# Sync engine of a decoder-block kernel: the loads of weight pieces issued ahead of the four transposes of the tokens

### Which function is being tuned?

```python
def reference(x, ...):                       # x: (16, 2048, 1024) float32
    h = _rmsnorm(x, g_mix_pre)
    proj = h @ w_in + b_in                   # pool inputs, q, k, v, gates
    y_pool = _multiscale_pool(u_pool, ...)   # windows 2, 4, 8, 16
    y_attn = _sliding_window_sink_attention(q, k, v, sinks)
    merged = g_pool * (y_pool @ w_branch_pool) + g_attn * (y_attn @ w_branch_attn)
    x = x + _rmsnorm(merged @ w_out, g_mix_post)

    h2 = _rmsnorm(x, g_mlp_pre)
    ff = square(relu(h2 @ w_up)) @ w_down    # w_up: 1024 x 4096, w_down: 4096 x 1024
    return x + _rmsnorm(ff, g_mlp_post)
```

### What was edited?

In the loop over the tiles of the first pass, SyncE issues a tile's first load of pieces before it waits for the end of the up products of the tile before and before it issues the four transposes. The stores, and the second load of tiles 3 and 5, stay where they are. The loads, the stores and the transposes themselves are not altered.

```diff
         for t in range(NT):
+            if t in STAGE_UP:
+                stage_load(STAGE_UP[t])
+            elif t in STAGE_DOWN:
+                stage_load(STAGE_DOWN[t])
             if t >= 1:
                 sp.wait_ge(*ge(*up_done(0, t - 1, 3)))
                 load_h2T(*((0, t + 1) if t < LAST else (1, 0)))
             if t in STAGE_UP:
-                stage_load(STAGE_UP[t])
                 stage_store(STAGE_UP[t])
-            if t in STAGE_DOWN:
                 stage_load(STAGE_DOWN[t])
             if t == LAST:
```

### What did one profiled run look like?

One profiled execution on the slowest core, in us unless ns is written; L12 is line 12 of the kernel. 1 busy time (PEld: TensorE's weight loads), 2 busy tenths in 40 slices (PEclk: granted clock), 3 DMA queues, 4 the chain that ended last, 5 costly groups with the idle time before them and its releaser, 6 DMA issues.

```text
span 1545.2 us, 30824 instructions; the slowest of 8 cores (1534.1 to 1545.2 us)
## 1 busy us (share of the span) xinstructions
PE 1460.0 (94%) x9008; PEld 826.2 (53%) x9008; DVE 1066.9 (69%) x1841; ACT 687.1 (44%) x1578; POOL 647.7 (42%) x827
## 2 busy tenths in 40 slices
PE   4889999999999999999999899999999999999996
PEld 2444444444444444444656646665677556755672
DVE  4666757677676757635677667677767777777777
ACT  3665545445454535435324324423445345534552
POOL 3856767767676757421112101211223234323432
PEclk9999999999999999999999999999999999999999
DMA  8865888787787846355515543462993765577455
GB/s 207 163 140 114 231 131 228 130 211 137 195 154 177 158 113 156 116 152 169 160 49 133 123 150 97 123 194 98 282 260 61 131 109 88 87 129 153 72 90 124
DMA packets 179105, 223.94 MB, mean 145 GB/s; under 512 B 119296, under 2 KB 122368, under 8 KB 178048
## 3 DMA queue, kind: packets, MB, share of 16 engines
q1 hardware_dynamic: 167632, 163.75, 39.3%
q0 software_dynamic: 11024, 58.20, 24.2%
q10 hardware_dynamic: 288, 0.01, 0.0%
HBM read 141.18 MB, written 98.30 MB: 155 GB/s over the span
## 4 chain that ended last, share of the span: by engine, by line
PE 75%; DVE 8%; issue 5%; DMA 5%; ACT 2%; SPq 2%; POOL 2%; DVEq 0%; ACTq 0%; POOLq 0%
PE pb L757 11%; PE pa L772 6%; PE pa L914 6%; PE ps L878 6%; PE pa L878 5%; PE pb L914 4%; PE ps L914 4%; PE pb L878 4%; PE pt L878 3%; PE pb L662 3%; PE pa L786 3%; PE pa L787 3%; PE ps L692 3%; PE pt L914 2%; DMA xres<-x 2%
## 5 line engine op out<-in xcount | busy, mean ns | idle before, releaser
L1843 POOL TENSOR_TENSOR act<-rl 128x512 bf16<-128x512 f32 x60 | 64.5, 1074 | 393.0 <-ACT rl L1184 393.0
L757 PE MATMUL pb<-hT,wmix 128*128 128x512 bf16 x960 | 225.0, 380 | 0.7 <-ACT wmix L1038 0.5
L757 PEld LDWEIGHTS pb<-hT,wmix 128*128 128x128 bf16 x960 | 87.4, 98 | 102.8 <-issue 12.6
L1025 ACT ACTIVATE prob<-ps,att 128x129 f32<-128x129 f32 x256 | 90.7, 367 | 96.2 <-DVE att L1326 90.6
L1826 POOL TENSOR_TENSOR merged<-gt 128x512 bf16<-128x512 f32 x58 | 75.8, 1307 | 66.0 <-DVE gt L1347 65.8
L1429 DVE TENSOR_TENSOR sx<-act 128x512 bf16<-128x512 bf16 x180 | 69.5, 421 | 49.1 <-ACT act L1196 43.9
L1761 POOL TENSOR_SCALAR stats<-stats 128x1 f32<-128x1 f32 x126 | 35.7, 283 | 148.9 <-ACT gt L1047 62.1
L914 PE MATMUL ps<-wdn,act 128*128 128x512 bf16 x360 | 85.0, 379 | 7.8 <-ACT act L1196 7.5
L1764 POOL TENSOR_TENSOR stats<-stats,mhalf 128x1 f32<-128x1 f32 x126 | 83.3, 661 | 18.7
L1347 DVE SCALAR_TENSOR_TENSOR gt<-gt,pa 128x512 f32<-128x512 f32 x116 | 74.8, 678 | 22.6 <-PE pa L772 22.6
L1819 POOL TENSOR_TENSOR pn<-prob,att 128x512 bf16<-128x512 f32 x64 | 72.6, 1134 | 37.6 <-DVE att L1339 37.6
(11 more groups left out here) (288 smaller groups left out, 3481.2 us busy)
## 6 DMA issues: line engine op xcount, KB each, us to landing
xres<-x SPq DMA_DIRECT2D x34, 512.0 KB, 5.2
xin<-x SPq DMA_DIRECT2D x30, 512.0 KB, 6.4
y<-xres SPq DMA_DIRECT2D x30, 512.0 KB, 4.3
h_d<-h2b SPq DMA_DIRECT2D x32, 256.0 KB, 2.7
s_wup<-w_up POOLq DMA_DIRECT2D x16, 512.0 KB, 8.3
s_wdn<-w_down POOLq DMA_DIRECT2D x16, 512.0 KB, 8.4
ff_d<-ff_even SPq DMA_DIRECT2D x8, 1024.0 KB, 4.2
ff_d<-ff_odd SPq DMA_DIRECT2D x8, 1024.0 KB, 7.9
```

Source lines behind the costliest of these rows:

```text
L757: m = pe.matmul(bank[f], lhsT=wmix[:, fo, c0:c0 + 128], rhs=hT[:, t % 3, k, :], start=k == 0, stop=k == 7)
L1025: sc.activation(out=prob[:, j, 0:129], in_=score_part(0, 129)[:, j, :], func=AF.Exp, scale=-1.0, bias=small(hs, NM)[:, j:j + 1], accum_out ...
```

### What were the times without the change?

| what | value |
|---|---|
| time, median of 3 runs | 1554.34 us (1550.38 to 1555.69) |
| the profiled execution's own time | 1546.28 us |
| its span on the slowest core (core 6) | 1545.2 us |
| spans of the 8 cores | 1534.1 to 1545.2 us |
| mean granted clock of TensorE, by core | 0.992 to 0.995 |
| TensorE (PE) busy | 1460.0 us, 94% |
| VectorE (DVE) busy | 1066.9 us, 69% |
| ScalarE (ACT) busy | 687.1 us, 44% |
| GpSimd (POOL) busy | 647.7 us, 42% |
| PE in the chain that ended last | 75% |
| transfers on the hardware queue q1 | 163.75 MB, 39.3% of 16 engines |

### What did the forecast say?

PE, 94% busy, was taken as the bound. Core 6's terms, 9.8 + 2.2 + 1.5 - 1 = 12.5 us, were counted as 10 us for the median: 1554.3 - 10 = 1544 us, range 1538 to 1551 us.

### Faster or slower?

The edit saved 0.51% of the run time.

The kernel with the change took 1546.2 us (median of six) against 1554.4 us for the kernel before, 8.2 us less: a ratio of 0.9949, interval 0.9929 to 0.9968, that is a gain of 5 to 11 us. The three times that stood in the profile's table before were joined by three more of the same kernel; six in all give the 1554.4.

What follows compares the result with a forecast made beforehand.

Steps and rivals of the forecast that it cites:

- That PE's stall hangs on the late load: First MLP pass, core 6: late first loads hold VectorE, so PE waits 6.5 us in tile 3, 3.3 us in tile 5.
- When the load would go and land: Tile 3, core 6: load ahead of the transposes goes at about 867, takes 7.2 us, lands at about 874; VectorE wants 873.7.
- The term of 1 us: Tile 3: about 1 us of wait for the early load stays, subtracted in the sum; next to none in tile 5.
- That the second loads of tiles 3 and 5 would gain nothing: Second steps of tiles 3 and 5: loads still follow a store, so PE's 4.0 us there stay.
- That no other wait would grow: Not stated as a term: the sum for core 6 holds no amount for growth of PE's other waits.
- That the later transposes cost nothing: Transposes start some 6 us later everywhere, but token sums reading them start at 904.91, over 20 us after they would land.
- The clock after a stall: PE's granted clock falls to 0.55 for 5 us after tile 3's stall, costing about 2.2 us; 1.5 us for tile 5.
- The sum: Core 6: 9.8 + 2.2 + 1.5 - 1 = 12.5 us; three other cores lost 6.6 to 7.6 us; 10 us for the median.

Runs made afterwards that it cites:

- the second series: The change measured again on chip 14 beside three experiments, with shared runs of the kernel before: 1537.6 against 1548.4 us, ratio 0.9926.

### Why was the prediction right, and which terms were off?

The prediction was 1544 us with a range of 1538 to 1551, and faster by over 0.3% with a chance of 0.80. The time was 1546.2 us, 0.5% faster. The main cause of the outcome: in tiles 3 and 5 of the first MLP pass VectorE stood idle until a 1 MB load of weight pieces landed, because SyncE had spent about 10 us on issuing four transposing transfers ahead of it, and TensorE, the bound, stood in turn until VectorE emptied a bank. That was 4.7 to 9.8 us a core before, 7.5 in the mean, and it is gone with the change on every core.

- **That PE's stall hangs on the late load.** Right, and shown twice. With only the loads of tiles 3 and 5 issued early the kernel took 0.9931 of the time before, as the whole change did in the same series (0.9926); with only the other four loads issued early, 1.0001. With SyncE's order untouched and VectorE's first sum of pieces made one unit later, it took 0.9927.
- **When the load would go and land.** For core 6 it was put at about 867 us with the landing at about 874, against 873.7 at which VectorE wants it, leaving 1 us of wait (the three figures by themselves leave 0.5). It was issued at 866.00, the view of transfers gives 5.7 us to landing in place of 7.2, so it was there at about 871.7; no wait was left. The term of 1 us was too cautious, and the early load did not suffer from the transposes behind it.
- **That the second loads of tiles 3 and 5 would gain nothing.** Right in the mean of the cores: PE's wait that follows from them was 2.3 us a core before and 2.5 us after. On a single core it wanders: core 6, for which 4.0 us were to stay, went to 1.9 us, core 0 from 1.4 to 3.9 us.
- **That no other wait would grow.** This term was not in the sum, and it is not quite nothing. Between 750 and 1090 us all of PE's waits together fell from 15.7 to 9.3 us in the mean of the cores, 6.4 us, where the wait that went had been 7.5. On core 6, PE's wait for ScalarE's `act` grew from 2.3 to 4.4 us.
- **That the later transposes cost nothing.** Right: no engine waited for them on any core, and on core 6 the token sums that read them began at 896.62 us, over 20 us after the last was issued (874.24).
- **The clock after a stall.** It was counted as 2.2 us for the stall of tile 3 and 1.5 us for that of tile 5, from a granted clock of 0.55 over 5 us, near the lower of its two levels (1.2 and 2.4 GHz). In the second series the kernel without the early loads of tiles 3 and 5 had a stretch of 317.1 us and 16.9 us of PE waits of all kinds (750 to 1090 us, mean of the cores), the change a stretch of 306.5 us and 10.0 us: 317.1 - 306.5 - (16.9 - 10.0) = 3.7 us are left for the slow restarts and the rest. The forecast for core 6 was 2.2 + 1.5 = 3.7 us, so the size was right, though part of the agreement is luck, since this is a mean of cores that stalled for less than core 6. On the slowest core without those early loads, a stall of 6.85 us was followed by a granted clock of 0.50 from 885 to 890 us, eight matmuls that take 1.04 us elsewhere took 1.86 us, and the clock was 1.00 again from 892 us on. The Trainium skill, "TensorE: Matmul & The Clock Gate", Part 1, says that half rate is the default and that activity releases it; these rows agree.
- **The sum.** 10 us were forecast for the median. 8.2 us came in the first series, with an interval of 5 to 11 us, and about 11 us in the second (1548.4 to 1537.6), so 10 us cannot be told from either. The 10 was an allowance between core 6's 12.5 us and three cores with less of the same wait, not a term of its own. In the two profiles of the first series, the second die had the forecast gain, 10.6 us in the stretch, and the first die only 5.9. There the granted clock was lower through the whole stretch, also where nothing stalled. Cores 1 and 5 of the kernel after, same columns as above:

```profile
925.00:975.00 50.00, 49.65 (x334) 32.87 (x332) 36.34 (x66) 19.49 (x34) 8.19 (x8) 0.97 0.44 124
```

```profile
925.00:975.00 50.00, 49.62 (x344) 33.33 (x343) 37.49 (x68) 19.22 (x34) 8.15 (x8) 1.00 0.44 123
```

Both PEs are equally busy, but the first has 0.97 of the clock and the second 1.00. Cut into pieces of 5 us, core 1's row shows that 0.97 is a mean over a short fall, and not a level that is held; these are the fall and the piece after it, and the other seven have 1.00:

```profile
930.00:935.00 5.00, 5.00 (x41) 4.17 (x39) 3.23 (x7) 2.89 (x6) 2.08 (x2) 0.82 0.75 145
935.00:940.00 5.00, 5.00 (x41) 4.07 (x40) 4.27 (x9) 1.94 (x4) 0.18 (x1) 0.90 0.09 21
940.00:945.00 5.00, 4.84 (x24) 2.05 (x22) 1.91 (x5) 3.23 (x6) 1.86 (x2) 1.00 0.00 0
```

PE was busy all through the fall and before it, so this is another thing than the slow restart after a stall. In all six executions with the change in this series the cores of the first die had a mean clock of 0.985 to 0.991, and in five of them that die held the slowest core; the one profiled execution before had 0.992 or 0.993 there. On core 0 the clock after was already 0.98 from 250 to 500 us, where it was 1.00 before and where the program is the same. In the second series the first die had 0.994 to 0.996 in the profiled execution with the change, so a lower clock does not belong to it. Nor does the lower clock show that the change lost anything in the first series: there the kernel before was slower too, by 6.0 us (1554.4 against 1548.4), and the kernel with the change by 8.6 us (1546.2 against 1537.6). The six times before may well hold the same lower clock, but their clocks were not recorded, except for the profiled one; so whether the change can bring about any of it there stays open.

### What carries over to other kernels?

Where a queue is filled in program order, look at what a late load stands behind, and count back from its first reader: an engine that is not the bound can stop the one that is, by not emptying its banks. Only the loads whose reader comes early are worth moving (two of six here), and moving the reader later does the same. On a chip with eight cores read such a gain core by core, since the slowest core may be another one after the change.

### What did the runs show of the hardware?

- Four transposing transfers hold SyncE for long, and for longer with other transfers in flight. Over the eight cores, four took 7.8 us in the mean in tile 1 of the kernel before, where no load of pieces stood ahead of them, and 11.6 us with the 1 MB load issued just ahead (11.8 us in the second series). In tiles 2 to 6 they took 9.5 to 10.5 us in the mean behind the stores of a step, and 8.8 to 9.9 us with the change, behind the load, once the stores to `s_sum` had landed. A plain load of 1 MB issued ahead of them took 0.37 us. The Trainium skill, "Trainium Kernel Development and Optimization", Key Constraints, says that transfers of all queues run on the same 16 engines and interleave. The longer times beside a load fit that, but all of these transfers were issued by SyncE, so they do not test it for several queues.
- The dies of one chip can differ by 2 to 3% in granted clock over tens to hundreds of microseconds at the same work (0.97 and 1.00 above) in runs that are otherwise steady. From 757 to 1085 us of the profiled execution after, the four cores of the first die had 0.98 and those of the second 1.00, and the first die's gain in the stretch was 5.9 us against 10.6 us.
